# Norms applied to the products instead of the operands, a gelu in stages and a scan spread beside the attention output in a two-block fp32 kernel

**Profiler page.** How to read it: one execution, slowest core, us unless ns; L and a number is a source line. 1 busy time by engine, 2 the same in 40 slices (tenths; PEclk the granted TensorE clock), 3 DMA queues, 4 the chain that set the end, 5 groups by cost and what they waited for, 6 DMA issues and landing times.

```text
span 3258.1 us, 40376 instructions
## 1 busy us (share of the span) xinstructions
PE 2969.1 (91%) x15557; PEld 2397.9 (74%) x15557; DVE 1911.4 (59%) x3332; ACT 1131.7 (35%) x1810; POOL 390.2 (12%) x397
## 2 busy tenths in 40 slices
PE   7978998989889978989997978978989999999998
PEld 2447677877667866768776767754688999999887
DVE  3228778676767665452453547777455666666444
ACT  3232322323223234232342443222334444444443
POOL 5760000000100000000001003545000000000000
PEclk9989999999889999999999988886598999999999
DMA  8846245353434653232332443321043555555665
GB/s 323 275 145 209 81 143 190 107 169 100 136 126 159 223 201 117 90 105 91 117 115 85 149 139 109 121 89 51 15 142 120 185 186 183 181 182 183 200 193 168
DMA packets 151393, 480.60 MB, mean 148 GB/s; under 512 B 17040, under 2 KB 18064, under 8 KB 150032
## 3 DMA queue, kind: packets, MB, share of 16 engines
q1 hardware_dynamic: 138816, 435.22, 40.7%
q10 hardware_dynamic: 9824, 33.88, 2.8%
q0 software_dynamic: 2560, 8.91, 0.9%
HBM read 464.84 MB, written 13.11 MB: 147 GB/s over the span
## 4 chain that ended last, share of the span: by engine, by line
PE 49%; DVE 8%; issue 3%; ACT 3%; DMA 2%; POOL 1%; DVEq 0%; ACTq 0%; SPq 0%; POOLq 0%
PE bank L1012 14%; PE bank L1014 14%; PE bank L1013 14%; DMA first_block_work<-w_mod_cols 1%; ACT split_weights L2013 1%; DVE split_weights L1334 1%; PE bank L1205 1%; PE bank L1268 1%; PE bank L1220 1%; PE bank L1212 1%; PE bank L1127 0%; PE bank L1247 0%; PE bank L1248 0%; PE bank L1213 0%; DVE common L1454 0%
## 5 line engine op out<-in xcount | busy, mean ns | idle before, releaser
L1334 DVE TENSOR_TENSOR split_weights<-common,split_weights 128x1024 fp32r<-128x1024 f32 x636 | 791.8, 1253 | 711.4 <-ACT split_weights L2013 683.9
L2013 ACT ACTIVATE split_weights<-common 128x1024 fp32r<-128x1024 f32 x636 | 664.3, 1053 | 929.9 <-PE bank L1014 877.0
L1012 PE MATMUL bank<-split_weights,features 128*128 128x512 f32 x1920 | 808.0, 421 | 50.3 <-DVE first_block_work L1541 15.6
L1014 PE MATMUL bank<-split_weights,features 128*128 128x512 f32 x1920 | 762.4, 397 | 0.0
L1013 PE MATMUL bank<-split_weights,features 128*128 128x512 f32 x1920 | 761.6, 397 | 0.0
L1012 PEld LDWEIGHTS bank<-split_weights,features 128*128 128x128 f32 x1920 | 369.1, 192 | 167.6 <-issue 54.6
L1013 PEld LDWEIGHTS bank<-split_weights,features 128*128 128x128 f32 x1920 | 369.3, 192 | 79.5 <-issue 11.3
L1014 PEld LDWEIGHTS bank<-split_weights,features 128*128 128x128 f32 x1920 | 367.8, 192 | 81.1
L1012 PE MATMUL bank<-ffn_input_split,split_weights 128*128 128x256 f32 (+1 forms) x1376 | 391.6, 285 | 3.3 <-DVE ffn_input_split L1778 1.6
L1013 PE MATMUL bank<-ffn_input_split,split_weights 128*128 128x256 f32 (+1 forms) x1376 | 390.4, 284 | 0.0
L1014 PE MATMUL bank<-ffn_input_split,split_weights 128*128 128x256 f32 (+1 forms) x1376 | 390.0, 283 | 0.0
(11 more groups left out here) (294 smaller groups left out, 3428.0 us busy)
## 6 DMA issues: line engine op xcount, KB each, us to landing
common<-w_in SPq DMA_DIRECT2D x260, 512.0 KB, 3.3
common<-w_up SPq DMA_DIRECT2D x172, 512.0 KB, 4.2
first_block_work<-w_mod_cols SPq DMA_DIRECT2D x256, 256.0 KB, 3.7
common<-w_out SPq DMA_DIRECT2D x96, 512.0 KB, 3.3
common<-w_down SPq DMA_DIRECT2D x84, 512.0 KB, 4.1
old_stream<-w_mod SPq DMA_DIRECT2D x64, 512.0 KB, 5.0
trig<-common ACTq DMA_DIRECT2D x32, 272.0 KB, 4.6
second_block_work<-trig POOLq DMA_DIRECT2D x32, 272.0 KB, 3.6
```

What stands on the lines that cost most here:

```text
L1012: e.matmul(out_ap, xs[0], ws[0], start=first, stop=False)
L1014: return e.matmul(out_ap, xs[0], ws[1], start=False, stop=last)
L1334: e.tensor_tensor(lo, raw, hi.bitcast(F32), ALU.subtract).then_inc(*low_done.tick(("lo", m)))
L2013: e.activation(split_slots[:, 0, i, 0:words], raw_slots[:, m % RAW, 0:words], ACT.Copy).then_inc(*high_done.tick(("high", m)))
```

**Starting point.**

| | value |
|---|---|
| time, median of 3 runs | 3252.51 us (3250.86 to 3259.26) |
| profiled execution: its time | 3260.05 us |
| profiled execution: span | 3258.1 us |
| granted TensorE clock, mean | 0.937 |
| TensorE busy | 2969.1 us (91%) |
| VectorE busy | 1911.4 us (59%) |
| ScalarE busy | 1131.7 us (35%) |
| GpSimd busy | 390.2 us (12%) |

**Task.**

```python
xn = rmsnorm(h, mix_norm)
z = xn @ w_in                                  # 2048 -> 1024 + 512 + 256 + 64
u, q_a, kv_a, k_pe = split(z)
# s5_mixer(u): per group of 16 channels a complex diagonal scan over the positions
h_ = scan(lam_bar, b_bar @ u);  y = real(c @ h_) + d_skip * u
g = gelu(y);  ya = g * sigmoid(g @ w_glu + b_glu)
# mla_mixer: 8 heads of 128 + 64, chunked mask
q = rmsnorm(q_a, q_a_norm) @ w_q_b
kv = rmsnorm(kv_a, kv_a_norm) @ w_kv_b
yb = softmax(q @ k.T * scale + mask) @ v
y = concatenate([rmsnorm(ya, out_norm_ssm), rmsnorm(yb, out_norm_attn)])
h = h + y @ w_out
x = rmsnorm(h, ffn_norm)
gate, val = split(x @ w_up)                    # 2048 -> 2 x 5504
gate = conv over three positions(gate) + conv_b
h = h + (silu(gate) * val) @ w_down
return rmsnorm(h, final_norm)[:, 16:]

def rmsnorm(x, g):
    return x * rsqrt(mean(x * x, axis=-1) + 1e-6) * g
```

**Modification.** In the norms of the mixer's input, of the attention output, of the mixer's output and of the feed-forward input, the operand is multiplied by the gain alone (ScalarE writes the high part, VectorE the low part). The row of 1/rms is kept in a tile and multiplied into each column of products on VectorE, as it leaves its PSUM bank. The squares, the row and its spreading are put among the columns. The norms of the query and key/value latents stay as they were, with their steps put some columns later. The scan gives way three times in a step, is advanced by amounts given with each piece of work, and goes on beside the attention's output columns; what is left of it is done after them. Gelu is made in three stages put between pieces of the scan and with fewer VectorE operations, and the splitting of its output follows in two more. Additions to the residual stream are made by GpSimd, after VectorE has scaled the product into a temporary. The meta tokens are loaded earlier. In the feed-forward part gate and value are scaled by the row out of their banks before the convolution and the gating.

```diff
--- before.py
+++ after.py
...
 PACE, LAST_PACE = (0.36, 0.45), (0.65, 0.8)
+SCAN_PACE = 0.5
...
+    def side(self, work=1.0):
         self.clock += 1
...
-            self.credit += self.pace
-            if self.credit >= 1.0:
+            self.credit += self.pace * work
+            while self.side_work and self.credit >= 1.0:
                 self.credit -= 1.0
                 self.advance(self.side_work)
...
         self.do("reload_stream", l)
+        if l == DEPTH - 1:
+            self.do("meta_load", l)
...
     def scan(self):
-        fed = set()
+        shaping, splitting = [], []
+
+        def shape():
+            if shaping:
+                i, stage = shaping.pop(0)
+                self.do("gelu", i, stage)
+                if stage == 2:
+                    splitting.extend(((i, 3), (i, 4)))
+            elif splitting and self.in2_done:
+                self.do("gelu", *splitting.pop(0))
         self.do("scan_load", 0)
         self.do("scan_load", 1)
+        while self.u_ready < 1:
+            yield
+        self.do("scan_feed", 0)
...
-            if step + 1 < SJ and self.u_ready > (step + 1) // 4:
+            shape()
+            yield
+            if step + 1 < SJ:
+                while self.u_ready <= (step + 1) // 4:
+                    yield
                 self.do("scan_feed", step + 1)
-                fed.add(step + 1)
+            shape()
             yield
             if step > 0:
                 self.do("scan_read", step - 1)
                 if (step - 1) % 4 == 3:
-                    i = (step - 1) // 4
-                    self.do("gelu", i, tuple(self.rb))
-                    self.rb[1] = ("g_ready", i)
+                    shaping.extend(((step - 1) // 4, stage) for stage in range(3))
+            yield
+        while shaping or splitting:
+            shape()
+            yield
 
...
-            self.side()
...
+            self.side(2.9)
+
+    def gained(self, name, f):
+        self.do("gain_high", name, f)
+        self.gained_end()
+        self.to_gain.append(("gain_low", name, f))
+
+    def gained_end(self):
+        while self.to_gain:
+            self.do(*self.to_gain.pop())
...
         self.do("second_loads")
         for f in range(KT):
             self.do("h_turn", f, 3 + f % 5, self.copies())
-        self.do("b_blocks")
+            self.gained("mix", f)
+        self.gained_end()
         self.do("h_square")
-        self.norm("mix", KT)
-        for m in range(2):
-            for i in range(0, ST, 4):
-                self.do("b_turn", m, i, 3 + (2 * m + i // 4) % 4, self.copies())
-        self.do("c_blocks")
-        self.side_work.append(self.scan())
-        self.pace = 0.5
-        for ct in (*IN2_ORDER, ST + (QL + KL) // P):
+        held = []
+        for i, ct in enumerate((*IN2_ORDER, ST + (QL + KL) // P)):
             bank = self.next_acc()
             self.columns(("in2", ct), bank, 2, "mix", 0, 0, T2)
-            self.do("in2_out", ct, bank)
-            self.u_ready += ct < ST
-            if ct == 5:
-                self.norm("qa", QL // P, self.next_acc())
-            if ct == 6:
-                self.norm("kva", KL // P, self.next_acc())
-        self.do("turn_pe", "k", self.next_acc())
+            held.append(("in2_out", ct, bank))
+            if i == 0:
+                self.do("h_mean")
+                self.do("b_blocks")
+            if i == 1:
+                self.row_turn("mix")
+                self.do("row_spread", "mix")
+                self.do("c_blocks")
+            if i == 2:
+                for m in range(2):
+                    for at in range(0, ST, 4):
+                        self.do("b_turn", m, at, 3 + (2 * m + at // 4) % 2, self.copies())
+                self.side_work.append(self.scan())
+                self.pace = SCAN_PACE
+            if i >= 2:
+                while held:
+                    step = held.pop(0)
+                    self.do(*step)
+                    self.u_ready += step[1] < ST
+            for name, n, first in (("qa", QL // P, 9), ("kva", KL // P, 11)):
+                if i == first:
+                    bank = self.next_acc()
+                    for f in range(n):
+                        self.sum_squares(name, f, n, bank)
+                    self.row_mean(name, n, bank)
+                    self.row_turn(name)
+                if i == first + 1:
+                    self.do("row_spread", name)
+                    self.do("norm_features", name)
+        self.in2_done = True
...
                     self.do("q_pe_out", n - MH, bank)
-                    self.do("turn_pe", n - MH, self.next_acc())
-                self.side()
+                    turns.append(n - MH)
...
                 self.do("v_products", c, n, bank, m)
-                self.side()
+                self.side(1.4)
...
                 self.do("mla_scale", x - 1)
             if 0 <= x - 2 < units:
                 self.do("mla_turn", x - 2)
-            self.side()
+            self.side(2.0)
             if 0 <= x - 3 < units:
                 self.do("mla_values", x - 3)
+                if (x - 3) % 3 == 2:
+                    self.gained("attn", (x - 3) // 3)
+        self.gained_end()
         self.squares = {0: ("mla_valued", units - 1), 1: ("mla_valued", units - 1)}
-        self.norm_tmp = {0: ("mla_turned", units - 2), 1: ("mla_turned", units - 1)}
-        self.norm("attn", ST, self.next_acc())
-        self.add_projected("attn", ST, False)
-        self.pace = 1.0
+        self.add_projected("attn", 0, 6)
         self.side_all()
-        self.do("split_g")
...
             self.columns(("glu", ct), bank, 1, "g", 0, 0, TQ)
             self.do("glu", ct, bank)
-            if ct > 0:
-                self.sum_squares("ssm", ct - 1, ST)
-        self.sum_squares("ssm", ST - 1, ST)
-        self.norm("ssm", ST, 7, summed=True)
-        self.add_projected("ssm", 0, True)
-        self.sum_squares("ffn", KT - 1, KT)
-
-    def sum_squares(self, name, f, n):
-        self.do("square_sum", name, f, n, 7, self.squares.get(f % 2))
-        self.squares[f % 2] = ("squares_added", name, f)
-
-    def add_projected(self, name, x0, sums):
+            self.gained("ssm", ct)
+            if ct > 1:
+                self.sum_squares("ssm", ct - 2, ST, 7)
+        self.gained_end()
+        self.add_projected("ssm", ST - 2, 7)
+        self.gained_end()
+
+    def add_projected(self, name, summed, sums):
+        held, spread_at = [], KT
         for ct in range(KT):
             bank = self.next_acc()
-            self.columns(("out2", name, ct), bank, 1, name, x0, 0, TQ)
-            self.do("add_h", name, ct, bank)
-            if sums and ct > 0:
-                self.sum_squares("ffn", ct - 1, KT)
+            self.columns(("out2", name, ct), bank, 1, name, ST, 0, TQ)
+            held.append(("add_h", name, ct, bank))
+            if summed < ST:
+                for f in range(summed, min(summed + 4, ST)):
+                    self.sum_squares(name, f, ST, sums)
+                summed = min(summed + 4, ST)
+                if summed == ST:
+                    self.row_mean(name, ST, sums)
+                    self.row_turn(name)
+                    spread_at = ct + 1
+            elif ct == spread_at:
+                self.do("row_spread", name)
+            if ct >= spread_at:
+                while held and (held[0][2] < ct or ct == KT - 1):
+                    self.added(*held.pop(0))
+            if name == "ssm" and ct > 3:
+                self.sum_squares("ffn", ct - 4, KT, 7)
+        while held:
+            self.added(*held.pop(0))
+
+    def added(self, *step):
+        self.do(*step)
+        if step[1] == "ssm":
+            self.gained("ffn", step[2])
 
     def feed_forward(self):
-        self.do("ffn_begin")
-        self.squares, self.norm_tmp, self.rb = {}, {}, [None, None]
-        self.norm("ffn", KT, 7, summed=True)
+        for f in range(KT - 4, KT):
+            self.later(1 + (f - KT + 4) // 2, "square_sum", "ffn", f, KT, 7, ("squares_added", "ffn", f - 2))
+        self.later(2, "row_mean", "ffn", KT, 7, self.rb_before)
+        self.later(3, "row_turn", "ffn", self.cols_before)
+        self.later(4, "row_spread", "ffn")
         self.acc_banks = 4
         for f in range(FT):
             self.columns(("up_g", f), (2 * f) % 4, 2, "ffn", 0, 0, TQ)
             self.columns(("up_v", f), (2 * f + 1) % 4, 2, "ffn", 0, META - Q0, TQ)
+            if f == 0:
+                self.do("ffn_begin")
             self.do("gated", f, (2 * f) % 4, (2 * f + 1) % 4)
...
     norms = dict(
         mix=(h_t, KT, D, "mix_g", x_s, 0, 0, T2, "h_ready"), qa=(qa_t, QL // P, QL, "qa_g", qa_s, 0, 0, T2, "qa_ready"),
         kva=(kva_t, KL // P, KL, "kva_g", kva_s, 0, 0, T2, "kva_ready"),
-        attn=(q_nope, ST, DS, "attn_g", x_s, ST, 0, TQ, "o_ready"), ssm=(u_t, ST, DS, "ssm_g", x_s, 0, Q0, T2, "ya_ready"),
```

(199 more changed lines are left out.)

181 lines of the change are left out of this document (91 added, 90 removed).

**Effect.** About level: a run takes 0.47% less time than it did.

| | before | after |
|---|---|---|
| time, median | 3252.51 us (3250.44 to 3259.78) | 3239.14 us (3237.05 to 3243.82) |
| ratio to before | | 0.9953, 95% interval 0.9938 to 0.9968 |
| span of the profiled execution | 3258.1 us | 3237.2 us |
| granted clock, mean | 0.937 | 0.946 |

Each kernel ran five times here. The quotient of the two medians is 0.9959, inside the interval of the ratio.

The account below looks back on a forecast made before the run. TensorE was meant to bound where the change acts, but up to 2520 us only in part. Minus 135 us removed, plus 51 given back, is minus 84 us, so 3168 us, range 3122 to 3214.

Parts of the forecast that it names:

- Pause before the w_in columns: Before the w_in columns: about 25 of the first 47 us removed, since only turning and gain splits stay ahead.
- W_in columns: In the w_in columns: about 30 us removed, from the latent norms' pauses, clock 0.89 and the scan's late start.
- Query, key and value products: In this stretch: about 45 us removed, with some 6 scan steps in place of 13, at about 8 us each.
- Attention with its norm before: In the attention at half clock: about four more scan steps, 4 us each, plus 16 us.
- the 30 us for norms: Norms of attention, mixer and feed-forward part: about 30 us removed, of which the last alone takes 22 us.
- Attention's output columns: About 8 scan steps move beside these columns; VectorE's work there rises from 32 to about 72 us, plus 20 us.
- Gated unit: Around the gated unit of the mixer: 5 us removed.
- the rest of the scan and the gelu: Draining what is left of scan and gelu: adds 15 us.
- GpSimd's additions hide: GpSimd's additions to the residual stream were claimed to hide, with no time given back for them.
- the added scalings hide: Feed-forward part: TensorE busy 80 of 80 us, VectorE at 49; the added scalings hide and give nothing.

**Why the forecast had the direction right and the size wrong.**

The forecast said 3168 us (range 3122 to 3214), 84 less than before: 135 us removed, 51 given back. The kernel took 3239.1 us; the change brought 13 us by the medians (ratio 0.9953, 95% interval 0.9938 to 0.9968). The main cause of the small gain is that two stretches that were to gain or to stay the same became slower by the order of work on VectorE and ScalarE: the up projection by 26.8 us and the mixer's output columns by 13.8 us. In both, an added operation lengthened the chain of hand-overs that VectorE and ScalarE go through from one piece of weights to the next. With both orders repaired (the gate of the up projection scaled one piece of weights earlier, the gain of the mixer's output made one column later) and all of the change's work kept, the kernel took 3194.4 us, ratio 0.9791 (0.9777 to 0.9806), 67 us under the 3261.6 us of the kernel before on that chip.

Point by point, each stretch from its first matmul to that of the next:

- **Pause before the w_in columns: 25 us forecast, 26.6 measured (47.1 to 20.5 us).** Right: only turning and gain splits stay ahead of the columns.
- **W_in columns: 30 forecast, 17.1 measured (160.8 to 143.7).** Too much. TensorE's busy time fell from 144.7 to 132.3 us, at a clock of 0.96 instead of 0.89, but its idle time only from 15 to 11 us. Work that had stood in the pause moved in among the first columns: VectorE waits 3.5 us for GpSimd's zeroing of the blocks and then builds them, while the low part of the next weights stands behind, and TensorE waits for it twice, 5.8 us in all (total us, times, longest):

```profile
PE bank L1102 <- DVE split_weights L1428: 5.8, 2, 4.3
DVE second_block_work L1823 <- POOL second_block_work L2638: 3.5, 1, 3.5
```

- **Query, key and value products: 45 forecast, 43.0 measured (104.8 to 61.8).** Right, with 6 scan steps in place of 13, as counted from the new pace. Seven steps at the forecast's 8 us each would have been 56 us; it took 45, and 43.0 us for seven steps is about 6 us each.
- **Attention with its norm before: about 16 given back for four more scan steps, against a share of the 30 us for norms; measured -1.3 in sum (113.6 to 112.3).** It holds 9 steps instead of 7, so two more and not four, and the 14 us that the norm took before (2334 to 2348 us) are gone, which pays for them.
- **Attention's output columns: plus 20 forecast, plus 24.5 measured (52.0 to 76.5).** Right in kind: with a faster scan that left no step there they took 55.6 us. VectorE is busy 63.6 of 76 us, GpSimd 50.8. Moving the steps there was still worth it: the faster scan made the other stretches 46 us longer, and the kernel took 3265.4 us, no better than before (ratio 1.0011, 0.9999 to 1.0023).
- **Gated unit: 5 us and the mixer norm's share to be gained, 15 to be paid for the rest of the scan and the gelu; measured plus 5.8 (40.9 to 46.7).** Near in size by luck. What is left of scan and gelu costs nothing to be seen here: the first three columns take 11.8 us, 11.7 before. The norm behind the columns, 8 us, is gone, but each of the last five columns takes 7.0 us instead of 4.45, 13 us in all: the gain stands ahead of the next high part of the weights here as well, TensorE stands idle for 1.9 us a column, and its clock was 0.75 there, where it had been 1.00. Both repairs left this order as it is, and the stretch at 46.9 us. It is read from the trace; no run moved the gain here.
- **Mixer's output columns: a share of the 30 us for norms was to be gained and nothing to be paid; measured plus 13.8 (63.8 to 77.6).** This step failed. "GpSimd's additions hide" looked at busy time: 0.9 us in a column of 3.3. But ScalarE multiplied the new residual by the gain as soon as GpSimd had added it, ahead of the next high part of the weights, and so the addition stood in a ring: low part, scaling, addition, gain, high part, low part, 4.1 us a round. With the gain one column later and nothing else changed the stretch took 57.2 us and the kernel 3221.3 us (ratio 0.9875, 0.9859 to 0.9892); 6 us of that gain lie in the up projection. With the additions on VectorE again and the gain not moved the ring was 3.6 us and the stretch 69.8 us: taking GpSimd out of the ring brings back 7.8 us, opening the ring by the order brings back 20.4 us.
- **Up projection: nothing forecast, plus 26.8 measured (508.0 to 534.8).** This is the larger failure. "TensorE is busy 80 of 80 us with VectorE at 49, so the added scalings hide" is the mistake: the 0.84 us a tile do fit into VectorE's idle time, but one of them was put ahead of ScalarE's first convolution term and behind the last low part. That made the time in which no low part is made 4.97 instead of 3.87 us a tile. There are three buffers for loaded weights and three for split ones, and a load is issued when a low part is done. So loads were issued later and ScalarE waited 75.0 us for them instead of 15.1; tiles came every 11.75 us instead of 11.5, and after a late load the step of 13 to 14 us was not made up, where before one of 12.2 us was followed by one of 10.7. With the gate scaled one piece of weights earlier, the value scaled behind the convolution, and the same instructions otherwise, the stretch took 507.6 us and the kernel 3215.0 us (ratio 0.9857, 0.9842 to 0.9871). Moving only the value's scaling brought nothing (536.5 us): it had filled a wait already. Whether a fourth buffer would do as well was not tried.

The account after both repairs: behind the first block the profiled execution took 1269.0 us against 1336.9 before, 67.9 us less, against 84 forecast. The rest of the miss is 13 us in the w_in columns and smaller amounts in the attention's output columns and the gated unit. Of the 13 us of the w_in columns the trace ties at most 5.8 us, TensorE's two waits, to the blocks built there; no run tried it, and the rest stays open.

**What to carry to other kernels.**

An instruction added to an engine that has idle time is free only where that idle time lies: before calling it hidden, write down the engine's order around it and follow who waits behind it, above all whether the supply of weights (split, release, load) stands in the same queue. A hand-over to a slack engine inside a loop is free only if no engine of the loop waits for it in the same round; consuming its result one round later took 20 us off here, and no further buffer, since the sum stays in its tile. The gated unit shows that the same order can stand unnoticed in a stretch whose total came out about as forecast, so the time of one round is worth reading, not only the sum. A TensorE busy of 100% says nothing of how little slack the supply behind it has; the time between two refills beside the period does.

**What the runs showed of the hardware.**

VectorE's low part of a piece of weights (128x1024, two inputs in SBUF, the on-chip memory) takes longer while GpSimd works. In the kernel before, first in the stretch of the scan (1968 to 2236 us), then in the up projection, where GpSimd stands still (durations in ns, least/median/most):

```profile
L1334 DVE TENSOR_TENSOR split_weights<-common,split_weights x40: 1212/1779/1796, 1971.2 to 2230.7; 128x1024 fp32r<-128x1024 f32 x40
```

```profile
L1334 DVE TENSOR_TENSOR split_weights<-common,split_weights x168: 1218/1225/1227, 2519.3 to 2999.4; 128x1024 fp32r<-128x1024 f32 x168
```

That is 0.55 us more in the median, 45%. After the change VectorE's scaling of a product, with one input in PSUM, the memory of the products, took 404 to 429 ns in all 32 cases of the two output stretches, beside the scan as well. One slow low part, with GpSimd's operations around it, and last the second of these operations at another time, with no low part beside it:

```profile
1991.87 1.78 DVE L1334 TENSOR_TENSOR split_weights<-common,split_weights 128x1024 fp32r<-128x1024 f32 x1
1991.32 1.24 POOL L2531 TENSOR_TENSOR old_stream<-second_block_work 128x272 f32<-128x272 f32 x1
1992.53 1.75 POOL L2537 TENSOR_TENSOR second_block_work<-second_block_work 128x272 f32<-128x272 f32 x1
2114.96 0.76 POOL L2537 TENSOR_TENSOR second_block_work<-second_block_work 128x272 f32<-128x272 f32 x1 [1.53 <-PE bank L1213]
```

The low part starts 0.55 us after GpSimd's first operation and ends at 1993.65 us, 1.09 us behind the end of that operation (1992.56), about what it takes alone. GpSimd's next one, 0.76 us long alone, starts before the low part ends, takes 1.75 us and ends at 1994.28 us, 0.63 us behind it. So each waited for about what was left of the other's. The Trainium skill, page "SBUF — State Buffer", section "SBUF: two separate sides", says that a VectorE operation with two SBUF inputs and a GpSimd operation that reads SBUF take turns at a shared pair of ports, held for the whole instruction. The trace agrees: the operation with two SBUF inputs is slowed and the one with a PSUM input is not, and the low part's 0.55 us are near the 0.69 us that were left of GpSimd's operation when it started. It makes scan steps dear where VectorE is the full engine, and it is one reading of why the faster scan's five further steps cost 30.5 us among the w_in columns, 6 us each; that was not measured apart.

TensorE's granted clock was 0.54 in the attention before the change, 0.58 after and 0.53 with the faster scan, although TensorE was busy 104 of 113 us there after the change; in the other stretches shown from the w_in columns on it was 0.82 to 0.99 after the change. These are means over a stretch; its two levels are 1.2 and 2.4 GHz, that is 0.50 and 1.00. The change moved work out of and into the attention and hardly altered its clock. In the gated unit the clock went the other way: with idle times of 1.9 us a column it was 0.75 on average, and the 24 matmuls of a column took 4.7 us, where before the change they took 3.2 us at 1.00.
